# RWKV-7 chunk inverses: the diagonal 16x16 blocks solved on VectorE, the doubling on TensorE begun at level 4

**Profiler page.** The page is one execution under the profiler, slowest core; times in us unless marked ns, Lnnn a source line. Parts: engine busy times, 40 slices in busy tenths (PEclk is TensorE's granted clock), DMA queues, the critical chain, the costliest instruction groups (busy, mean ns, idle before and its releaser), DMA issues.

```text
span 1658.7 us, 30899 instructions
## 1 busy us (share of the span) xinstructions
PE 1479.2 (89%) x12499; PEld 1323.7 (80%) x12499; DVE 856.9 (52%) x1749; ACT 489.8 (30%) x938; POOL 34.0 (2%) x40
## 2 busy tenths in 40 slices
PE   5899766799999899999979997659999989999997
PEld 3699644699975799999958985449999649999997
DVE  3552876766763625322455339685667444442223
ACT  1533447334320221111133352554333022111102
POOL 1000000000000000000000000000000001000000
PEclk9999887799999899999989998779999998999999
DMA  9633362100002279999563334330000133999960
GB/s 309 209 115 111 118 204 78 50 2 6 2 12 97 53 235 297 293 296 297 183 206 102 114 128 156 100 127 1 1 6 2 37 102 85 297 294 294 296 205 39
DMA packets 170555, 230.61 MB, mean 139 GB/s; under 512 B 16452, under 2 KB 131288, under 8 KB 170280
## 3 DMA queue, kind: packets, MB, share of 16 engines
q1 hardware_dynamic: 167296, 221.86, 41.2%
q0 software_dynamic: 1600, 5.64, 1.2%
q10 hardware_dynamic: 1512, 1.08, 0.3%
HBM read 225.67 MB, written 2.88 MB: 138 GB/s over the span
## 4 chain that ended last, share of the span: by engine, by line
PE 78%; DVE 12%; ACT 4%; issue 4%; DMA 2%; SPq 0%; ACTq 0%; POOLq 0%; DVEq 0%; POOL 0%
PE ps L668 63%; PE ps L672 4%; PE ps L674 4%; PE ps L673 4%; ACT ar_a L1975 2%; PE ps L680 2%; DMA ring<-in_ada_w 1%; DMA ring<-in_w_in 1%; DVE ar_a L1482 1%; DVE ar_a L1486 1%; DVE ar_a L1672 1%; DVE ar_a L1471 1%; DVE ar_a L1465 0%; DVE h_t L1663 0%; DVE h_t L1678 0%
## 5 line engine op out<-in xcount | busy, mean ns | idle before, releaser
L668 PE MATMUL ps<-h_t,ring 128*128 128x128 f32 x2688 | 310.1, 277 | 5.0 <-ACT h_t L1975 5.0
L668 PEld LDWEIGHTS ps<-h_t,ring 128*128 128x128 f32 x2688 | 306.6, 194 | 5.4 <-issue 5.4
L668 PE MATMUL ps<-y_t,ring 128*128 128x128 f32 (+1 forms) x1600 | 240.8, 309 | 0.3
L668 PEld LDWEIGHTS ps<-y_t,ring 128*128 128x128 f32 x1600 | 201.6, 192 | 34.7 <-issue 1.8
L1975 ACT ACTIVATE ar_a<-ps 128x384 f32<-128x384 f32 (+3 forms) x186 | 74.9, 446 | 459.3 <-PE ps L668 405.7
L1911 DVE TENSOR_TENSOR ar_a<-ps,ar_a 128x256 f32<-128x256 f32 x42 | 17.8, 425 | 247.9 <-ACT ar_a L1975 247.9
L668 PE MATMUL ps<-h_t,ar_a 128*128 128x128 f32 x1152 | 138.4, 276 | 0.0
L668 PEld LDWEIGHTS ps<-h_t,ar_a 128*128 128x128 f32 x1152 | 133.3, 192 | 1.3
L674 PE MATMUL ps<-ar_a_r,ring_r 128*128 128x384 f32 x368 | 124.1, 337 | 0.0
L1975 ACT ACTIVATE h_t<-ps 128x384 f32<-128x384 f32 x172 | 84.5, 491 | 126.1 <-PE ps L668 126.1
L668 PE MATMUL ps<-ar_a,h_t 128*128 128x128 f32 (+2 forms) x1008 | 114.3, 284 | 0.0
(11 more groups left out here) (323 smaller groups left out, 2092.6 us busy)
## 6 DMA issues: line engine op xcount, KB each, us to landing
ring<-in_moe_w SPq DMA_DIRECT2D x126, 1024.0 KB, 5.7
ring<-in_ada_w SPq DMA_DIRECT2D x48, 1024.0 KB, 6.0
ring<-in_w_in SPq DMA_DIRECT2D x24, 1024.0 KB, 6.8
ring<-in_w_out SPq DMA_DIRECT2D x8, 1024.0 KB, 7.2
cst<-shape_constants POOLq DMA_DIRECT2D x1, 1923.0 KB, 7.8
out<-ar_a POOLq DMA_DIRECT2D x3, 512.0 KB, 2.9
ar_a<-in_x_sample SPq DMA_DIRECT2D x1, 1024.0 KB
ring<-in_w_in SPq DMA_DIRECT2D x2, 512.0 KB, 4.7
```

The lines of the kernel that those rows point to most:

```text
L668: return pe.matmul(out, lhsT, rhs, start=start, stop=stop)
```

**Timings so far.**

- time, median of 3 runs: 1661.53 us (1661.05 to 1662.10)
- the profiled execution: its time, its span: 1660.39 us, 1658.7 us
- mean granted TensorE clock: 0.941
- PE busy: 1479.2 us (89%), 12,499 matmuls
- DVE busy: 856.9 us (52%)
- ACT busy: 489.8 us (30%)
- chain that ended last: PE 78%, DVE 12%, ACT 4%, issue 4%, DMA 2%
- the doubling matmuls W (`ps<-h_t,ar_a`): x1152, 138.4 us busy, 276 ns mean
- the mask on W (L1724): x144, 76.8 us, 550 ns mean
- 32x32 transposes (L1663): x120, 68.0 us, 574 ns mean
- evictions of a bank by ScalarE into ar_a (L1975): x186, 446 ns mean
- DMA: 230.61 MB, mean 139 GB/s

**Reference program.**

```python
def step(S, inp):
    r_t, w_t, k_t, v_t, kk_t, kka_t = inp
    sa = jnp.einsum('bhvk,bhk->bhv', S, kk_t)
    S = (S * w_t[:, :, None, :] - sa[..., None] * kka_t[:, :, None, :]
         + v_t[..., None] * k_t[:, :, None, :])
    return S, jnp.einsum('bhvk,bhk->bhv', S, r_t)

s_final, ys = lax.scan(step, s0, xs, reverse=reverse)
```

**Patch.** For all three stages, raw L matrices (`LD`) are made by TensorE ahead of stage 0, and ScalarE copies them to SBUF. Transfers collect their 288 diagonal 16x16 blocks in DRAM and bring them back with one block per partition (48 partitions for each direction, three stages side by side). VectorE inverts them all by substitution, 14 steps of two instructions on 112 partitions. The inverses are written into a DRAM image of block-diagonal 128x128 matrices, whose zeros were written once at the start of the launch. Each stage fetches its 12 matrices from there in two transfers, VectorE transposes them, and TensorE begins at level 4. In stages 1 and 2 the fetch is issued when the last matmuls that read the old inverse are done. The masks of L2, M1 and M2 of stage 0 are applied before the levels rather than after. The diff, cut to its core:

```diff
+INV = 2064
+UNIT = 8 * INV
+DIAG = 3 * 12 * UNIT
...
+    for d in range(2):
+        jobs += [(f"LD{s}{2 * d + h}", "a") for s in range(3) for h in range(2)]
...
-        for lv in range(1, 7):
+        for lv in range(4, 7):
...
+        low_in = ar_a[:, 6144:6912].rearrange("p (s r c) -> p s r c", s=3, r=16)
+        inv_b = y_t[:, 1152:1920].rearrange("p (s r c) -> p s r c", s=3, r=16)
+        inv_t = y_t[:, 1920:2112]
+        low_f = nc.dram_tensor("low_blocks", (36 * 8, 256), F32).ap()
+        low_s = low_f.rearrange("(u b) (r c) -> b r u c", b=8, r=16)
+        low_l = low_f.rearrange("(d s q) x -> d q s x", d=2, s=3)
+        diag_s = nc.dram_tensor("inverse_blocks", (P, DIAG // P), F32).ap()
+        diag_f = diag_s.rearrange("a b -> (a b)")
+        diag_put = diag_f.rearrange("(s q x) -> q s x", s=3, x=INV)[:, :, 0:16 * P].rearrange("q s (r c) -> q s r c", c=P)[:, :, :, 0:16]
+        diag_get = diag_f.rearrange("(s u x) -> s u x", s=3, u=12)[:, :, 0:P * P].rearrange("s u (i j) -> s i u j", j=P)
...
+                def send_blocks(raw, u0, u1):
+
+                    for b in range(8):
+                        sp.dma_start(low_s[b, :, u0:u1], raw[16 * b:16 * b + 16, 0:u1 - u0, 16 * b:16 * b + 16]).then_inc(S["ld_in"], 16)
+
+                sp.wait_ge(S["emptied_a"], table["LD11"].count)
+                send_blocks(raw_d[0], 0, 12)
+                sp.wait_ge(S["emptied_a"], table["LD21"].count)
+                send_blocks(raw_d[1], 12, 18)
+                sp.wait_ge(S["emptied_a"], table["LD23"].count)
+                send_blocks(raw_d[2], 18, 36)
+                sp.wait_ge(S["ld_in"], 16 * 24)
+                for d in range(2):
+                    sp.dma_start(low_in[64 * d:64 * d + 48].rearrange("q s r c -> q s (r c)"), low_l[d]).then_inc(S["low_read"], 16)
+                sp.wait_ge(S["solved"], 1)
+                sp.wait_ge(zeroed, 16)
+                sp.sem_inc(sp_passed, 1)
+                for s in range(3):
+                    for d in range(2):
+                        sp.dma_start(diag_put[48 * d:48 * d + 48, s], inv_b[64 * d:64 * d + 48, s]).then_inc(S["inv_out"], 16)
+                    sp.wait_ge(S["inv_out"], 32 * s + 32)
+                    if s > 0:
+                        sp.wait_ge(S["bank_full"], table[f"u{s - 1}3"].n + 1)
+                    for d, m in ((0, m_x), (1, m_xt)):
+                        sp.dma_start(m[:, 2 * d:2 * d + 2].rearrange("p g i t -> p (g i) t"), diag_get[s, :, 6 * d:6 * d + 6]).then_inc(S["inv_in"], 16)
+
                 def expert_part(k, e, i):
...
             g.dma_start(cst[:, C_REST:C_N], consts_d[:, C_REST:C_N]).then_inc(cst_rest, 16)
+            g.dma_start(diag_s, zeros_d).then_inc(zeroed, 16)
             with g.Fori(0, DEPTH) as l:
...
                 for d in range(2):
                     pe.wait_ge(S["f_ready"], 2 * d + 2)
+                    for s in range(3):
+                        row_halves("LD", s, d, f_be, f_al)
+                for d in range(2):
                     row_halves("LT", 0, d, f_be, f_al)
                 ada(12)
...
@@ -1027,9 +1081,9 @@
-                    for lv in range(1, 7):
+                    for lv in range(4, 7):
                         for g4 in range(4):
-                            if lv == 1:
+                            if lv == 4:
...
                         for g4 in (pair, pair + 1):
                             v.wait_ge(S["emptied_v"], table[f"LT{s}{g4}"].count)
-                            go(TTT(m_lt[:, g4], m_lt[:, g4], idb, ALU.add), "lt_ready")
-                        for g4 in (pair, pair + 1):
-                            v.wait_ge(S["lt_ready"], 4 * s + g4 + 1)
-                            go(TTT(m_xt[:, g4], m_lt[:, g4], cc(C_LVT if pair == 0 else C_LV).unsqueeze(1).to_broadcast([P, 3, P]), ALU.mult), "xt0_ready")
-                        for g4 in (pair, pair + 1):
-                            v.wait_ge(S["xt0_ready"], 4 * s + g4 + 1)
-                            flip(m_x[:, g4], m_xt[:, g4], "x1_ready")
+                            go(TTT(m_lt[:, g4], m_lt[:, g4], idb, ALU.add), "v_chain")
+
+                def solve_blocks():
+
+                    v.wait_ge(S["low_read"], 32)
+                    tri = cc(C_TRI, 256).rearrange("p (r c) -> p r c", r=16).unsqueeze(1)
+                    go(TTT(inv_b[0:48], low_in[0:48].rearrange("p s c r -> p s r c"), tri[0:48].to_broadcast([48, 3, 16, 16]), ALU.mult), "v_chain")
+                    go(TTT(inv_b[64:112], low_in[64:112], tri[64:112].to_broadcast([48, 3, 16, 16]), ALU.mult), "v_chain")
+                    v.wait_ge(S["v_chain"], cnt["v_chain"])
+                    flat = inv_b.rearrange("p s r c -> p s (r c)")
+                    do(v.memset(flat[:, :, 0:256:17], 1.0))
+                    for k in range(1, 15):
+                        n = 15 - k
+                        t_ = inv_t[0:112, 0:3 * n * k].rearrange("p (s i c) -> p s i c", s=3, i=n)
+                        do(TTT(t_, inv_b[0:112, :, k + 1:16, k:k + 1].to_broadcast([112, 3, n, k]),
+                               inv_b[0:112, :, k:k + 1, 0:k].to_broadcast([112, 3, n, k]), ALU.mult))
+                        rows_ = inv_b[0:112, :, k + 1:16, 0:k]
+                        do(TTT(rows_, rows_, t_, ALU.add), "v_chain" if k < 14 else "solved")
+
+                def first_inverse(s):
+
+                    v.wait_ge(S["inv_in"], 32 * s + 32)
+                    for g4 in range(4):
+                        a_, b_ = (m_xt, m_x) if g4 < 2 else (m_x, m_xt)
+                        flip(a_[:, g4], b_[:, g4], "x1_ready")
 
                 def masked(s, n, dst, g4, name):
 
@@ -1715,8 +1787,18 @@
                 unit_lower(0)
                 ada_later(11)
                 norm_gain(8, SC2, "n2")
+                for j in range(2):
+                    go(TTT(on_at[:, j, :], o_at[:, j, :], o_at[:, j, :], ALU.mult), "o_ready")
+                solve_blocks()
+                for g4 in range(4):
+                    masked(0, "L2", m_l2, g4, "l2_masked")
+                for g4 in range(4):
+                    masked(0, "M2", m_m2, g4, "m2_masked")
+                for g4 in range(4):
+                    masked(0, "M1", m_m1, g4, "m1_masked")
                 for s in range(3):
-                    for lv in range(1, 7):
+                    first_inverse(s)
+                    for lv in range(4, 7):
...
 
                             pb = bc3(pre[d][:, :, TILE_OF[d][s]], 3, 64)
                             go(TTT(srk[:, d], (sri if s == 1 else srk)[:, d], pb, ALU.mult), "s0_ready")
-                    for g4 in range(4):
+                    for g4 in range(4 if s > 0 else 0):
                         masked(s, "L2", m_l2, g4, "l2_masked")
                     for g4 in range(4):
-                        masked(s, "M2", m_m2, g4, "m2_masked")
+                        if s > 0:
+                            masked(s, "M2", m_m2, g4, "m2_masked")
                         b = filled(f"rh{s}{g4}")
                         go(v.tensor_copy(rhs_b[:, g4], b[:, 0:192].rearrange("p (i v) -> p i v", i=3)), "emptied_v")
-                    for g4 in range(4):
...
                     ada_copy(10 + d)
+                for d in range(2):
+                    if d == 1:
+                        a.wait_ge(S["f_ready"], 4)
+                        a.wait_ge(S["rho_ready"], 4)
+                    for s in range(3):
+                        for g4 in (2 * d, 2 * d + 1):
+                            b = filled(f"LD{s}{g4}")
+                            go(act(raw_of(s, g4), b[:, 0:384].rearrange("p (i t) -> p i t", i=3), ACT.Copy), "emptied_a")
...
                     if s == 0:
-                        a.wait_ge(S["f_ready"], 4)
+                        a.wait_ge(S["ld_in"], 16 * 24)
...
+                            if s == 0 and d == 0 and name == "M2":
+                                a.wait_ge(S["ld_in"], 16 * 24)
```

More of the change, by code:

```diff
@@ L81 @@
 C_B32, C_B64, C_UI, C_LI, C_US, C_LS, C_ROT, C_NF, C_NB = (C_REST + 128 * i for i in range(9))
-C_LV = C_REST + 128 * 9
-C_LVT = C_LV + 7 * 128
+C_TRI = C_REST + 128 * 9
+C_LV = C_TRI + 256 - 4 * 128
+C_LVT = C_LV + 3 * 128
 C_COS = C_LVT + 7 * 128
@@ L129, in shape_constants @@
     put(C_NB, np.where(i >= j, 0.0, NEG))
-    for n in range(7):
+    put(C_TRI, np.tile(-np.tril(np.ones((16, 16)), -1).reshape(1, 256), (P, 1)))
+    for n in range(4, 7):
         b = 1 << n
@@ L210, in job_order @@
                 jobs += ([(f"X{s}{lv}{g}", "a")] if lv < 6 else []) + ([(f"T{s}{lv}{g}", "a")] if lv > 4 else [])
-            if lv == 2 and s == 0:
+            if lv == 4 and s == 0:
                 jobs += [("on0", "a"), ("on1", "a")]
@@ L265, with build @@
 POST = [(f"o{t}{h}", "a") for t in range(TT) for h in range(2)]
-def build(nc, A, O, consts_d, lconst_d):
+def build(nc, A, O, consts_d, lconst_d, zeros_d):
     with ExitStack() as ctx:
@@ L341, in build @@
         m_x, m_xt = unit(h_t, 0), unit(h_t, 1)
```

(20 more changed lines are left out.)

**Predicted.** TensorE was taken to set the pace where the change acts. Two layers of -32 + 9 = -23, plus 2 us for zeros, less 2 to 4 us for VectorE: -46 us, or 1616 us, 1597 to 1641 in 8 cases of 10.

**Effect.** New time over old: 0.9605, so faster.

The changed kernel takes 1596.2 us (1595.8 to 1597.4) beside 1661.3 us for the one before: 65.1 us less, a ratio of 0.9605 (95% interval 0.9592 to 0.9618). It is faster, and by more than the range of the prediction allowed.

What follows compares the result with a forecast made beforehand.

Steps and rivals of the forecast that it cites:

- Three levels of stages 1 and 2 vanish whole, 32 us a layer: Stages 1 and 2: doubling levels 1 to 3, unbroken TensorE matmuls of 16.2 us a stage, are lost whole.
- The fetches of stages 1 and 2 are hidden: Inverse fetches issued some 11 us before level 1 begins should land within 6 to 7 us, so they hide.
- The serial chain ahead of level 4 of stage 0 takes 39 us and costs 7 us a layer: Stage 0: copies, scatter, read, solve, store, fetch and transpose total 39 us; level 4 starts near 340, 7 us later.
- The low clock after the idle time adds 2 us: Stage 0: TensorE idles before level 4 and comes back at a lower clock, adding some 2 us.
- The extra products for all three stages run inside that wait: Stage 0: the added products for all three stages run while TensorE waits for level 4.
- Stage 0 loses 9 us a layer: Stage 0: level 4 starting 7 us later plus some 2 us of low clock, 9 us lost a layer.
- 2 us for the zeros at the start: Start of the kernel: copying 2.4 MB of zeros adds 2 us.
- 2 to 4 us from VectorE's shorter work ahead of a stage: Ahead of each stage VectorE drops a multiply and a transpose per group; the shorter chain saves 2 to 4 us.
- the stage-0 term: The forecast's loss in stage 0, 9 us a layer, counted for two layers in the sum.

**Why the prediction fell short.**

It forecast 1616 us, with 1597 to 1641 us as the range; the kernel took 1596.2 us. The direction and the place of the gain were right. The main cause of the outcome is the work that left TensorE in stages 1 and 2: three levels of 24 products there were 16.2 us of unbroken matmuls, in four stages over two layers, and with 0.8 us less waiting for VectorE ahead of each, 17.0 us of each stage are gone, 68 us in all. Stage 0 gives back 4.5 us of that over the two layers. With the new scheme in stage 0 alone, and stages 1 and 2 as they were, the kernel took 1.0013 times as long as before (0.9998 to 1.0027).

- **Three levels of stages 1 and 2 vanish whole, 32 us a layer.** Right: 2 x 16.2 us, read from the matmuls of before. TensorE was busy for all of 374.6 to 390.8 us there, at granted clock 1.00, so work taken out came out of the time one for one.
- **The fetches of stages 1 and 2 are hidden.** Right. Put off by a further store and its landing, 2.5 us in stage 1 and 4.0 us in stage 2 of layer 0, they left the time as it was (ratio 0.9593 beside 0.9605).
- **The serial chain ahead of level 4 of stage 0 takes 39 us and costs 7 us a layer.** This term was mis-sized, and it is the step that failed. The chain is real: its last eight scatter transfers sent twice cost 6.8 us, and 13 of its 14 solve steps left out gave back 15 us. But it took 30.6 us. The copies took 2.4 us for 3 forecast, the scatter 5.05 for 8, the read 3.2 for 3, the masks and the solve 11.7 for 12, the store 2.5 for 6, the fetch 5.05 for 6.5. Most of the error, 6.4 of 8.5 us, lies in the scatter and the store, the transfers of 64-byte pieces; the forecast had no row for such transfers, and the fetch makes 1.5 us more. The store has 1536 pieces of 64 bytes in two transfers and landed 2.5 us after its first issue; the scatter was paced by its issues, some 0.5 us for each. So level 4 was released 30.6 us after the factors were ready, where it had begun after 32.0 us before: earlier, not 7 us later.
- **The low clock after the idle time adds 2 us.** Nearly right: the two rounds of level 4 took 8.1 us from start to start in place of 5.6, 2.5 us more, behind a wait of 19.2 us whose last 14 us were granted 0.50. With 80 matmuls put into that wait the clock stayed at 1.00, the rounds took 2.94 and 2.84 us, and the stages of layer 0 ended 2.8 us sooner. This matches the Trainium skill, page "TensorE: Matmul & The Clock Gate", section "What's actually happening": the low clock is the default state and activity lifts it.
- **The extra products for all three stages run inside that wait.** Not where forecast: the new L products ran at 288.9 to 291.2 us (forward) and from 297.2 us on (backward), ahead of the chain or at its start, in time in which TensorE had been idle before (6.6 us up to 298.2). The wait of 19.2 us begins at 311.3 us. They cost nothing that the marks show.
- **Stage 0 loses 9 us a layer.** It lost 2.4 and 2.1 us, which is 13.5 us of the 20 us that the forecast lacked: level 4 starts 1.4 us earlier, two small products with their 1.3 us moved behind it, and the clock takes the rest.
- **2 us for the zeros at the start.** Not seen. The changed kernel reached the end of the factors of layer 0 at 299.92 us, the kernel before at 300.87. Over the kernels run with the zeros that mark lay between 298.84 and 301.93, so a cost of a microsecond isn't excluded, and no run isolated it.
- **2 to 4 us from VectorE's shorter work ahead of a stage.** Right: 0.8 us for each of four stages, nearly all of it a wait of TensorE for VectorE (0.74 us before, none after).

The forecast's terms add up to 46 to 48 us less, and it took the smallest of that. With the stage-0 term at its measured 4.5 us for two layers and the zeros left out, the same sum gives 64.8 us less for the levels (4 x 16.2), 4.5 more, and 3.2 less for VectorE: 63.5 us less, beside 65.1 measured. Of the rest, 1 us is that by which layer 0's stages were reached earlier in the profiled execution.

**What to carry to other kernels.**

Work taken from the engine that sets the pace pays in full where that engine runs without a gap, and where its replacement can be fetched ahead. The first stage, which has nothing before it to hide the replacement behind, is to be priced as a serial chain, link by link; here that chain just filled the time that it freed. The links of a chain of transfers are its issues and landings; here the count of small pieces was no guide to them. TensorE came back from the wait at a granted clock of 0.50. 80 matmuls without a use kept it at 1.00 and took 2.8 us from layer 0 in the trace, a gain that the measured times don't separate from none; 150 of them overran the wait and cost 26 us.

**What the runs showed of the hardware that was not expected.**

Transfers of 64-byte pieces were not slow: 96 KB in 1536 pieces of 64 bytes from SBUF to DRAM, in two transfers, landed 2.5 us after the first issue, with no other transfer on SyncE's queue. A scatter of 18 KB landed 1.72 us after its issue began, and its issue on SyncE took 0.45 us, so eight in a row cost more in issues (3.3 us) than in landing. The Trainium skill, page "DMA: Bandwidth & Descriptors", section "Latency and other measured facts", says that the fixed part of a transfer, some 2 us, is mostly the round trip to memory and shrinks when the memory is lightly loaded. The landings of 1.72 us here, and of 2.18 us for the store, are near that figure; no run here varied the load.

The new L products, done for all stages while VectorE still makes the factors, went with a higher granted clock: over 290 to 295 us it was 1.00 after and 0.50 before. No run isolated this, and the clock was higher a little ahead of them too (0.66 and 0.50 over 285 to 290 us). The 72 records of the L2, M1 and M2 products of stage 0, which before took 6.23 us, partly at the low clock, then took 4.78 us. They end at 311.28 us, where the wait begins, and gain nothing.
